# Adding the expert results to the rows: weights at the copy-out, accumulating DMAs from a table, one-hot matmuls for the last two experts

**Profile.** How to read it: one execution, slowest core, us unless ns; L and a number is a source line. 1 busy time by engine, 2 the same in 40 slices (tenths; PEclk the granted TensorE clock), 3 DMA queues, 4 the chain that set the end, 5 groups by cost and what they waited for, 6 DMA issues and landing times.

```text
span 759.3 us, 10049 instructions
## 1 busy us (share of the span) xinstructions
PE 673.0 (89%) x3401; PEld 539.5 (71%) x3405; DVE 424.0 (56%) x852; ACT 362.2 (48%) x612; POOL 110.0 (14%) x120
## 2 busy tenths in 40 slices
PE   2999988999999999999999999999629999999800
PEld 1786866866878888887888788786328888888600
DVE  4513755732435565545544344541577999999736
ACT  5333554521334343433434222531528999998714
POOL 6300000000000000002210112240221222221112
PEclk9999999999899999999999999999959999999965
DMA  8432310053211130212203131447749999999662
GB/s 279 99 111 56 112 55 1 2 166 123 85 57 56 40 115 1 84 56 78 62 1 98 56 100 56 164 166 253 259 142 353 330 333 316 323 338 330 219 237 113
DMA packets 86356, 110.56 MB, mean 146 GB/s; under 512 B 10177, under 2 KB 72740, under 8 KB 86308
## 3 DMA queue, kind: packets, MB, share of 16 engines
q1 hardware_dynamic: 80960, 99.40, 39.4%
q0 software_dynamic: 4608, 8.40, 3.1%
q10 hardware_dynamic: 740, 2.15, 0.7%
HBM read 105.73 MB, written 12.58 MB: 156 GB/s over the span
## 4 chain that ended last, share of the span: by engine, by line
PE 70%; DMA 16%; DVE 7%; ACT 3%; issue 3%; SPq 1%; DVEq 0%; POOLq 0%; ACTq 0%
PE bank L1677 17%; PE bank L1679 16%; PE bank L1678 16%; PE bank L1810 5%; DMA raw_c<-in_w_exp_up 5%; DMA raw_a<-in_w_exp_up 4%; PE bank L1783 3%; PE bank L1798 3%; DMA raw_b<-in_w_exp_down 3%; PE bank L1890 2%; DMA raw<-in_w_exp_down 2%; DVE m_lo L1443 1%; DVE x L1643 1%; PE bank L1819 1%; DMA xm<-in_x 1%
## 5 line engine op out<-in xcount | busy, mean ns | idle before, releaser
L1677 PE MATMUL bank<-hT_hi,w_hi 128*128 128x512 f32 (+1 forms) x384 | 155.1, 404 | 0.7 <-DVE w_lo L1326 0.6
L1679 PE MATMUL bank<-hT_hi,w_lo 128*128 128x512 f32 (+1 forms) x384 | 151.1, 394 | 0.0
L1678 PE MATMUL bank<-hT_lo,w_hi 128*128 128x512 f32 (+1 forms) x384 | 150.9, 393 | 0.0
L1326 DVE TENSOR_TENSOR w_lo<-raw,w_hi 128x1024 fp32r<-128x1024 f32 (+2 forms) x68 | 81.3, 1196 | 121.7 <-ACT w_hi L974 121.5
L974 ACT ACTIVATE w_hi<-raw 128x1024 fp32r<-128x1024 f32 (+2 forms) x68 | 67.2, 989 | 44.8 <-PE bank L1679 37.5
L1677 PEld LDWEIGHTS bank<-hT_hi,w_hi 128*128 128x128 f32 (+1 forms) x384 | 72.2, 188 | 17.2 <-DVE w_lo L1326 1.0
L1679 PEld LDWEIGHTS bank<-hT_hi,w_lo 128*128 128x128 f32 (+1 forms) x384 | 72.1, 188 | 16.6
L1678 PEld LDWEIGHTS bank<-hT_lo,w_hi 128*128 128x128 f32 (+1 forms) x384 | 72.4, 188 | 14.8
L998 ACT ACTIVATE prob<-prob,negmax 128x128 f32<-128x128 f32 (+1 forms) x80 | 44.9, 561 | 68.1 <-DVE negmax L1285 67.7
L1285 DVE CUSTOM_DVE_ANT_0 prob<-bank,master 128x128 f32<-128x128 f32 (+1 forms) x80 | 39.1, 489 | 62.1 <-PE bank L1779 22.7
L788 POOL TENSOR_SCALAR master<-dist 128x512 f32<-128x512 f32 x10 | 14.9, 1494 | 329.9 <-DVE negmax L1285 329.9
(11 more groups left out here) (319 smaller groups left out, 1290.1 us busy)
## 6 DMA issues: line engine op xcount, KB each, us to landing
raw<-in_w_in SPq DMA_DIRECT2D x22, 1024.0 KB, 6.2
raw_c<-in_w_exp_down SPq DMA_DIRECT2D x10, 512.0 KB, 6.4
raw<-in_w_exp_gate SPq DMA_DIRECT2D x9, 512.0 KB, 5.1
raw<-in_w_exp_up SPq DMA_DIRECT2D x9, 512.0 KB, 6.6
raw<-in_cmp_w SPq DMA_DIRECT2D x4, 1024.0 KB, 5.4
raw<-in_w_out SPq DMA_DIRECT2D x4, 1024.0 KB, 5.0
raw_a<-in_w_exp_gate SPq DMA_DIRECT2D x8, 512.0 KB, 4.9
raw_a<-in_w_exp_up SPq DMA_DIRECT2D x8, 512.0 KB, 7.0
```

What stands on the lines that cost most here:

```text
L1326: dve.tensor_tensor(piece_split(w_lo, a), piece_raw(a), piece_split(w_hi, a).bitcast(F32), ALU.subtract).then_inc(lo_done, 1)
L1677: pe.matmul(out_, a_hi, b_hi, start=start, stop=False)
L1678: pe.matmul(out_, a_hi, b_lo, start=False, stop=False)
L1679: return pe.matmul(out_, a_lo, b_hi, start=False, stop=stop)
```

**Old kernel.**

| what | us |
| --- | --- |
| median of the times | 763.28 |
| the profiled execution's own time | 761.04 |
| its span | 759.3 |
| stretch 588 to 722 (experts): PE / DVE / ACT busy, DMA share | 131.58 / 121.18 / 118.34, 0.90 |
| stretch 722 to the end: PE / DVE / ACT busy, DMA share | 0.00 / 18.64 / 10.62, 0.46 |

**Computes.**

```
combine = grp_weight[:, :, None] * within          # top-1 group, top-2 of its 4 experts
a = jnp.einsum('td,edh->teh', xt, w_exp_gate[e])
u = jnp.einsum('td,edh->teh', xt, w_exp_up[e])
hid = (jax.nn.silu(a) * u * combine[:, g, :, None])
out = out + jnp.einsum('teh,ehd->td', hid, w_exp_down[e])
...
x = x + out ; y = x * rsqrt(mean(x*x) + eps) * final_norm_g
```

**Change tried.** ScalarE's copy-out of an expert's results multiplies each row by the weight of its slot; these weights are laid out by slot once, by 24 small matmuls. GpSimd fills `y_dram` and a second table with zeros at the start of the kernel, by 32 DMAs of 256 KB. Only experts 0 to 13 are scattered into the table; GpSimd then adds the table to `x1` by eight accumulating DMAs of 512 KB, four for the first experts of the tokens and, each after the one of its tile, four for the second. The results of experts 14 and 15 stay in SBUF, in a high and a low part, and are brought to the rows of their tokens by 32 matmuls with one-hot matrices into PSUM, which VectorE adds to `x1`. The last norm is done by VectorE, with the squares and roots on ScalarE.

```diff
+BY_TABLE = NE - 2
...
+        over_dram = dram("over_dram", (2 * S, D), F32)
...
-        def gathered(i, c):
-
-            if i == 0:
-                return xg[:, c, :]
-            return raw_a[:, i - 1, D * c:D * c + D]
+        def last_part(part, r, half):
+
+            return part[:, r % 2, 4 * half:4 * half + 4, :].rearrange("p k t -> p (k t)")
...
-                sp.wait_ge(v_out, 16 * NOV)
-            for par in range(2):
-                sp.wait_ge(y_out[par], 8 * NE)
             for i in range(NB):
-                for c in range(2):
-                    t0 = S * c + P * i
-                    sp.dma_start(gathered(i, c), y_dram[t0:t0 + P, :]).then_inc(back_in[i], 16)
-            for i in range(NB):
-                if i < NB - 1:
-                    sp.wait_ge(fin_act, i + 1)
-                else:
-                    sp.wait_ge(fin_dve, 1)
+                sp.wait_ge(fin_dve, i + 1)
                 sp.dma_start(out_v[i], gained_rows(i)).then_inc(out_done, 16)
...
+            for table in (y_dram, over_dram):
+                for t in range(2 * NB):
+                    for half in range(2):
+                        pool.dma_start(table[t * P:t * P + P, 512 * half:512 * half + 512], zeros[:, :]
+                                       ).then_inc(filled, 16)
...
-            def scatter_rows(src, index, done):
-                pool.indirect_dma_start(out=y_dram[:, :], out_offset=bass.IndirectOffsetOnAxis(ap=index, axis=0),
+            def scatter_rows(table, src, index, done):
+                pool.indirect_dma_start(out=table[:, :], out_offset=bass.IndirectOffsetOnAxis(ap=index, axis=0),
                                         in_=src, in_offset=None, bounds_check=2 * S - 1, oob_is_err=False
                                         ).then_inc(done, 16)
 
             def scatter_expert(e):
                 pool.wait_ge(y_done, e + 1)
-                scatter_rows(y_sb[:, e % 2, :], dst_i[:, e:e + 1], y_out[e % 2])
+                scatter_rows(y_dram, y_sb[:, e % 2, :], dst_i[:, e:e + 1], y_out[e % 2])
+
+            def add_table(table, i, c, done):
+                t0 = S * c + P * i
+                pool.dma_start(x1[:, i, :], table[t0:t0 + P, :], accum_op=ALU.add).then_inc(done, 16)
 
             for e in range(NE):
                 if e >= 2:
@@ -849,10 +860,18 @@
                 gather_rows(xg[:, e % 2, :], ids[:, e:e + 1], xg_in[e % 2])
                 if e == 3:
                     pool.wait_ge(dst_ready, 1)
+                    pool.wait_ge(filled, 16 * 8 * NB)
                 if e >= 4:
                     scatter_expert(e - 4)
-            for e in range(NE - 4, NE):
+            for e in range(NE - 4, BY_TABLE):
                 scatter_expert(e)
+            for par in range(2):
+                pool.wait_ge(y_out[par], 8 * BY_TABLE)
+            for i in range(NB):
+                add_table(y_dram, i, 0, first_in[i])
+            for i in range(NB):
+                pool.wait_ge(first_in[i], 16)
+                add_table(y_dram, i, 1, second_in[i])
...
-            for i in range(NB - 1):
-                pool.wait_ge(acc_done, 2 * i + 2)
-                pool.tensor_tensor(gained_rows(i), x1[:, i, :], gfin[:, :], ALU.mult).then_inc(fgain_pool, 1)
...
 
                 act.wait_ge(e_used, 6 * NE if is_last(r, i) else 24 * i + 6 * r + 10)
+                if r == 0 and isinstance(i, int) and i == 0:
+                    act.wait_ge(w_ready, 1)
                 if not_before_2(r, i):
                     act.wait_ge(y_out[r % 2], 16 * (2 * i + r // 2))
+                w = w_slot[:, bass.ds(expert(r, i), 1)]
                 for half in range(2):
-                    ins = act.activation(y_sb[:, r % 2, 512 * half:512 * half + 512], y_bank(r, half)[:, :], ACT.Copy)
+                    ins = act.activation(y_sb[:, r % 2, 512 * half:512 * half + 512], y_bank(r, half)[:, :], ACT.Copy,
+                                         scale=w)
                 ins.then_inc(y_done, 1)
+
+            def round_last(r):
+
+                act.wait_ge(e_used, 6 * NE if r == 3 else 24 * (NE // 4 - 1) + 6 * r + 10)
+                for half in range(2):
+                    act.activation(last_part(xT_hi, r, half), y_bank(r, half)[:, :], ACT.Copy,
+                                   scale=w_slot[:, 12 + r:13 + r]).then_inc(last_hi, 1)
...
-                store_y(r - 1, i)
+                if not is_last(r, i):
+                    store_y(r - 1, i)
 
             rounds(act, act_opening, act_round)
             hidden_hi(3, NE // 4 - 1)
-            store_y(3, NE // 4 - 1)
+            round_last(2)
+            round_last(3)
...
-            def scale_rows(i):
-                act.wait_ge(last_root, i // 2 + 1)
-                act.wait_ge(fgain_pool, i + 1)
-                act.activation(gained_rows(i), gained_rows(i), ACT.Copy, scale=fstat[:, 3, i:i + 1]
-                               ).then_inc(fin_act, 1)
+                act.wait_ge(v_added, 32 * NB)
 
             for pair in range(2):
                 for i in (2 * pair, 2 * pair + 1):
-                    act.wait_ge(acc_done, 2 * i + 2)
+                    act.wait_ge(added, 2 * i + 2)
                     act.activation(h2[:, i, :], x1[:, i, :], ACT.Square, accum_out=fstat[:, 4, i:i + 1]
                                    ).then_inc(nsq_done, 1)
-                    if i == 2:
-                        scale_rows(0)
-                        scale_rows(1)
                 act.wait_ge(nvar_ready, pair + 1)
                 b = slice(2 * pair, 2 * pair + 2)
                 act.activation(fstat[:, 6, b], fstat[:, 5, b], ACT.Sqrt).then_inc(nstd_done, 1)
-            scale_rows(2)
...
+                link(dve.tensor_scalar(tok[:, :], bank[3][:, NE - 2:NE], float(EMPTY), None, ALU.add))
...
+                w_ab = rw[:, 5:7, :].rearrange("p c i -> p (c i)")
+                link(dve.tensor_tensor(w_in_tile, in_tile[:, :, :], w_ab.unsqueeze(2).broadcast_to([P, 2 * NB, NT]),
+                                       ALU.mult))
+                link(dve.tensor_copy(w_parts[:, 0, :, :], w_in_tile))
+                link(dve.tensor_tensor(w_in_tile, w_in_tile, w_parts[:, 0, :, :], ALU.subtract))
+                link(dve.tensor_copy(w_parts[:, 1, :, :], w_in_tile))
+                dve.tensor_tensor(w_parts[:, 2, :, :], w_in_tile, w_parts[:, 1, :, :], ALU.subtract
+                                  ).then_inc(w_parted, 1)
...
+                dve.wait_ge(w_mm, 1)
+                dve.tensor_copy(w_slot[:, :], bank[6][:, 0:NT]).then_inc(w_ready, 1)
                 hidden(0, 0)
 
+            def one_hot_rows():
+
+                dve.wait_ge(gained, 2 * NB)
+                for e in range(2):
+                    link(dve.tensor_scalar(tok4[:, e, :], edge[:, 0:NB], -1.0, tok[:, e:e + 1], ALU.mult, ALU.add))
+                    dve.tensor_tensor(onehot[:, e, :].rearrange("p (i t) -> p i t", i=NB),
+                                      lane[:, :].unsqueeze(1).broadcast_to([P, NB, P]),
+                                      tok4[:, e, :].unsqueeze(2).broadcast_to([P, NB, P]), ALU.is_equal
+                                      ).then_inc(onehots, 1)
+
+            def round_last(r):
+
+                for half in range(2):
+                    dve.wait_ge(last_hi, 2 * (r - 2) + half + 1)
+                    dve.scalar_tensor_tensor(out=last_part(xT_lo, r, half), in0=y_bank(r, half)[:, :],
+                                             scalar=w_slot[:, 12 + r:13 + r],
+                                             in1=last_part(xT_hi, r, half).bitcast(F32), op0=ALU.mult,
+                                             op1=ALU.subtract).then_inc(last_lo, 1)
+
             def dve_round(r, i):
+                if r == 1 and isinstance(i, int) and i == NE // 4 - 1:
+                    one_hot_rows()
...
+            round_last(2)
+            round_last(3)
+            for i in range(NB):
+                dve.wait_ge(second_in[i], 16)
+                for half in range(2):
+                    part = x1[:, i, 512 * half:512 * half + 512]
+                    dve.wait_ge(added_mm, 2 * i + half + 1)
+                    dve.tensor_tensor(part, part, bank[2 * i + half][:, :], ALU.add).then_inc(added, 1)
...
-            def add_results(i):
-                dve.wait_ge(back_in[i], 32)
-                for c, w in enumerate((w_a, w_b)):
-                    dve.scalar_tensor_tensor(out=x1[:, i, :], in0=gathered(i, c), scalar=w[:, i:i + 1],
-                                             in1=x1[:, i, :], op0=ALU.mult, op1=ALU.add).then_inc(acc_done, 1)
-                    dve.wait_ge(acc_done, 2 * i + c + 1)
...
-                dve.tensor_copy(fstat[:, 3, b], fstat[:, 2, b]).then_inc(last_root, 1)
-
-
-            add_results(0)
-            add_results(1)
+
+            def last_rows(i):
+
+                dve.scalar_tensor_tensor(out=gained_rows(i), in0=x1[:, i, :], scalar=fstat[:, 2, i:i + 1],
```

(94 more changed lines are left out.)

**After the run.** The kernel now needs 0.8% less time.

The changed kernel took 754.7 us (median of eight runs, 753.6 to 757.25) beside 760.99 us of the kernel before (eight runs, 759.28 to 763.36). The ratio is 0.992, with a 95% interval of 0.9901 to 0.9938: about 6 us faster. The profiled execution took 756.71 us, its span is 754.9 us.

What follows compares the result with a forecast made beforehand. Four engines almost equally busy to about 722 us, then a 37.4 us tail; transfers ending at 739 plus 13 us put the span's end at 752, the expert stage adds 1 to 2 us; predicted 757 us, range 747 to 767.

Steps and rivals of the forecast that it cites:

- The start of the transfers: In the tail: expert 13's scatter starts at 710.92 and lands, at the median of 6.7 us, near 717.6, completing the table.
- The transfers: Eight accumulating transfers, 4 MB: 17 us at the plain pace to 734.6, plus 4 to 5 us for reading x1: 739.
- the opposing way named in the prediction: Accumulating transfers at half the plain rate or less: table added only near 752, time 769 us; chance of slower overall 0.27.
- What follows the last transfer: At the kernel's end: 8.5 us grows by 1.4 for PSUM additions and 3.2 for VectorE's output products, to 13 us.
- The expert stage: In the balanced expert stage: weights by slot, scaled copy-outs and one-hot rows cost 1 to 2 us.
- The zero fill of the two tables: Zero fill of 8.4 MB, under a stage that TensorE bounds: counted as nothing.

**Why the prediction was right, and which of its terms were off.**

The forecast was 757 us, about 6 us less than the 763.28 known at the time; measured were 754.7 us beside 760.99, a gain of 6 us at a ratio of 0.992. The main cause is that the table's transfers start under the last two experts: with nothing altered but their start, held back until the last expert's results were split, the kernel took 762.86 us, ratio 1.0003 to the kernel before, and no gain was left. This is the mechanism that was forecast; that the sum came out so near is in part luck, as two of its terms were put together from errors of opposite sign.

**The start of the transfers, forecast near 717.6.** Right at 718.08, by luck. The scatter of expert 13, the last that the table waits for, started at 714.01 instead of 710.92, but landed in 3.2 us instead of the 6.7 us that were taken for it, and GpSimd issued the first transfer 0.87 us later. The 6.7 us are the median of all 16 scatters; in the profile of the kernel before, the one of expert 13 landed after 3.7 us. The rows agree with emptier queues as the reason, since the DMA share is 1.01 from 710 to 714.0 us and 0.43 while the scatter is under way in the changed kernel; no run tests this.

**The transfers, forecast at 21.4 us (17 at the plain pace and 4 to 5 for the addition).** This is the mis-sized term: it measured 24.2 us, from 718.08 to 742.31, and both its parts were wrong, in opposite directions. The plain pace was read from the first four transfers of the kernel before, 2 MB in 8.5 us, which contain the start-up. All eight of that kernel's read-backs were done 13.1 us after their first issue (727.71 to 740.85), and with the addition left out of the changed kernel's eight transfers they took 13.7 us (712.35 to 726.1). The addition costs about 10 us more than that, not 4 to 5. So the opposing way named in the prediction, half the plain rate or less, did occur in its condition, but not with its price of 769 us: half of a pace that is quicker than was assumed ends at 742, not at 752. The Trainium skill, "DMA: Bandwidth & Descriptors", Rules for kernel authors, says that an accumulating DMA reads its destination and writes it later. The rates, 190 GB/s with the addition and 386 without, agree with such additional traffic; no run here shows the read itself.

**What follows the last transfer, forecast at 13 us.** These are the additions from PSUM, the norm and the store. Right: 754.9 - 742.31 = 12.6 us.

**The expert stage, forecast 1 to 2 us longer.** Not shown. ScalarE's scaled copy-out became dearer, 684 ns instead of 596 at the median, but the distance from the first scatter's start to that of expert 13 was 122.9 us before, 125.0 after, and between 122.7 and 126.9 in four other kernels with the same copy-outs. The Trainium skill, "ScalarE: Activation LUTs", What ACT_TABLE_LOAD costs, puts each per-partition pointer operand at about 93 ns; the 88 ns measured here agree.

**The zero fill of the two tables, forecast at nothing.** Right: the 32 fills keep GpSimd's queue busy from 31.1 to 48.3 us and raise the DMA share between 30 and 100 us from 0.34 to 0.64, but GpSimd's next operation starts at 92.50 us after and 92.81 before, and TensorE's busy time in that stretch is 68.94 us beside 69.09.

**What the forecast did not separate.** It counted the early start and the accumulating transfers as one step. They are two, and only the first pays. With all 16 experts in the table and the accumulating transfers alone, the kernel took 768.35 us, ratio 1.0069, slower than before. With the early start and the one-hot matmuls, but plain read-back and the additions on VectorE, it took 753.2 us, ratio 0.9868. In the kernel before, the read-back was done by 740.85, and VectorE was what the end waited for: its weighted additions ended at 750.8, 23.1 us after the first issue. The accumulating transfers take these additions off it, but need 23.1 to 24.2 us themselves. They replace one chain by another of the same length.

**What to carry to other kernels.**

When the last results have to go through DRAM to come back in another order, let the final few take another path (here matmuls with one-hot matrices, on an engine that is idle by then), so that the round trip of the rest begins before the last work is done. Moving an addition from an engine into a DMA pays only if the end waits for that engine and the transfer is slowed by less than the engine is relieved: here VectorE had worked on for 10 us behind the plain read-back (740.85 to 750.8), and the addition made the transfers about as much longer. Price a transfer by the rate of its steady stretch and by its start-up separately, not by the mean of the first few, and take a transfer's time to landing from the row of that very transfer rather than from the median of all.

**What the runs showed of the hardware that was not expected.**

An accumulating transfer from DRAM into SBUF in float32 moved 190 GB/s at a DMA share of 0.96, where the same transfer without the addition moved 386 GB/s at 1.00; the accumulating pace was the same in three kernels, 23.1 to 24.2 us for eight transfers of 512 KB, whether matmuls, copies and subtractions ran beside it or not. GpSimd also needed longer to issue one: a single accumulating issue shows 0.85 to 0.87 us, a plain one 0.54 us.
